# Loading the four gate weight slots through ScalarE's DMA queue instead of SyncE's

## The chip, the cores and the metric

The kernel runs on all eight cores of one Trainium2 chip (trn2): four cores on each of its two dies. Every core runs the same program on its own share of the data, and no core waits for another. The metric is the device time of the slowest core in microseconds (us), median of the runs made. A core has five instruction streams that matter here: TensorE (PE in the profile, with PEld for its weight loads), VectorE (DVE), ScalarE (ACT), GpSimd (POOL) and SyncE (SP). SyncE, ScalarE and GpSimd can each start DMA transfers; a transfer started by SyncE goes into SyncE's queue (q1 in the profile), one started by ScalarE into ScalarE's (q10), and both queues are served by the core's 16 DMA engines.

## The reference

One layer of a hybrid decoder over 8 prompts of 2048 positions (one per core) and 128 single-position samples (16 per core), model width 1024. Cut to what matters:

```python
h = _rmsnorm(x, norm_g)
z = h @ w_in                                   # 1024 -> 6144
a_val, a_gl, a_gate, b_u, b_v, b_gate = jnp.split(z, [...], axis=-1)
a_in = a_val * jax.nn.sigmoid(a_gl)
a_conv = _depthwise_conv_valid(concat(conv_buf, a_in), conv_w, conv_b)     # width 31
a_out = jax.nn.silu(_layernorm(a_conv, a_ln_g, a_ln_b)) * jax.nn.silu(a_gate)
vn = _layernorm(b_v, b_ln_g, b_ln_b)
b_out = b_u * _spatial_gate(vn, w_s, b_s) * jax.nn.silu(b_gate)
y = _rmsnorm(x + jnp.concatenate([a_out, b_out], axis=-1) @ w_out, final_g)
```

The change touches only how `x` and the columns of `w_in` that make `a_gate` arrive in the first microseconds.

## The kernel before

Each core holds its 2048 + 16 positions as 17 tiles of 128 rows (the last has 16). The program has no planner: each engine's list of instructions is written out by hand, and semaphores tie them together. Its stages, in TensorE's order: the start-up with the `a_gate` projection, the convolution branch, the `b_v` projection, eight heads of `b_gate` and `b_u` with the spatial matrices, and the output projection.

The start-up is what the change touches. For each tile `t` of x:

- SyncE loads it (`load_x(t)`, 512 KB, one row of 4 KB per partition) into one of eight buffers `xf`. The first eight need wait for nothing.
- ScalarE takes its mean square (`mean_square(t)`, L615), GpSimd raises that to the power -0.5 (L1243), VectorE multiplies (`x_apply(t)`, L843) to give the normalised tile `xh`.
- TensorE transposes it (`x_transposes(p)`, L356; part p = 0, 1, 2, 3 holds two tiles each, parts 4 and 5 hold four), and ScalarE and VectorE each copy half of the result to `xT` (`x_out(p)`, L625 and L858). Both halves of part 0 also need `vec`, 28 KB of norm weights.

The weights of `a_gate` come as four slots of 256 columns. `load_gate(s)` loads 1024 KB, one row of 8 KB per partition, to `wst`; VectorE casts it to bf16 (`weight_cast(s)`, L848) into `ring`. TensorE's `gate(s, p)` (L372) is the projection of part p with slot s, ScalarE's `gate(s, p)` (L640) its silu. TensorE's order at the start is

```python
warm(28); x_transposes(0); warm(8); gate(0, 0); warm(10); x_transposes(1)
gate(1, 0); gate(0, 1); gate(1, 1); x_transposes(2); warm(3)
gate(2, 0); gate(0, 2); gate(1, 2); gate(2, 1); gate(2, 2); gate(3, 0)
```

`warm(n)` is n matmuls on ones whose result nobody reads (L338). VectorE's order is x_apply(0), x_apply(1), weight_cast(0), x_out(0), x_apply(2), x_apply(3), weight_cast(1), x_out(1), x_apply(4), x_apply(5), weight_cast(2), x_out(2), weight_cast(3), x_apply(6), x_apply(7). ScalarE's stands in the code below (L753 on): mean squares 0 and 1, x_out(0), mean squares 2 and 3, gate(0, 0), x_out(1), mean squares 4 and 5. SyncE's stands at L1425 on: x0, x1, slot 0, x2, x3, slot 1, x4, x5, slot 2, slot 3, x6, x7, and then the tiles that wait for a free buffer.

Of the kernel before, what the change touches and what calls it, by code (L numbers as in the profile page):

```python
# [74 lines left out]
def bf16_of(tile):  # L75

    return tile[:].bitcast(BF16)


def tile_of(n):  # L80

    return n * 128, (128 if n < 16 else NS)


def build_program():
    nc = bass.Bass("TRN2", target_bir_lowering=False, dynamic_dma_scratch_size=8192)

    def din(name, shape):
        return nc.dram_tensor(name, list(shape), F32, kind="ExternalInput").ap()
# [7 lines left out]
    win_d = din("w_in", [24, 128, 2048])  # L97
# [18 lines left out]
    with es:  # L116
# [3 lines left out]
        def at(name, off, shape, dt):  # L120
            return nc.alloc_sbuf_tensor_at("s_" + name, list(shape), dt, offset=off)
# [13 lines left out]
        def sem(name):  # L135
            return es.enter_context(nc.semaphore(name))
# [36 lines left out]
        wst = at("wst", r3, [128, 4, 2048], F32)  # L173
# [59 lines left out]
        d_wst = [sem("d_wst%d" % i) for i in range(4)]  # L233
# [375 lines left out]
        def _(act):  # L609
            def mean_square(t):  # L610
                P = tile_of(t)[1]
                act.wait_ge(d_xf[t % 8], 16 * (t // 8 + 1))
                if t:
                    act.wait_ge(act_ss, t)
                act.activation(out=junk[0:P, :], in_=xf[0:P, t % 8, 0:D + 1], func=AF.Square, scale=1.0 / 32,  # L615
                               accum_out=xss[0:P, t:t + 1]).then_inc(act_ss, 1)

            def x_out(p):
                col, n, t0, nt = PARTS[p]
                act.wait_ge(pe_xt, t0 + nt)  # L620
                if p == 0:
                    act.wait_ge(d_vec, 16)
                bk = bf16_of(pairs.of["xt", p, 0])
                for k in range(4):
                    ins = act.activation(out=xT[:, k, col:col + n], in_=bk[:, k * n:(k + 1) * n], func=AF.Copy,  # L625
                                         scale=ng[:, k:k + 1])
                ins.then_inc(act_xt, 1)
# [9 lines left out]
            def gate(s, p):  # L637
                col, n = G_COLS[p]
                act.wait_ge(pe_g, G_ORDER.index((s, p)) + 1)
                act.activation(out=mixA[:, 2 * s:2 * s + 2, col:col + n],  # L640
                               in_=pairs.of["g", s, p][:].rearrange("p (a b) -> p a b", a=2)[:, :, 0:n],
                               func=AF.Silu).then_inc(act_sg, 1)
# [102 lines left out]
            def y_square(n):  # L745
                P = tile_of(O_ORDER[n])[1]
                act.wait_ge(dve_ya, n + 1)
                if n:
                    act.wait_ge(act_ys, n)
                act.activation(out=yjunk[0:P, :], in_=yb[0:P, n % 4, :], func=AF.Square,  # L750
                               accum_out=yss[0:P, n:n + 1]).then_inc(act_ys, 1)

            act.dma_start(out=vec[:], in_=vec_d).then_inc(d_vec, 16)  # L753
            act.wait_ge(pool_c, 3)
            act.activation(out=yss[:, 0:1], in_=mhalf[:, 0:1], func=AF.Silu)
            mean_square(0)
            mean_square(1)
            x_out(0)
            mean_square(2)
            mean_square(3)  # L760
            gate(0, 0)
            x_out(1)
            mean_square(4)
# [600 lines left out]
        def _(sp):  # L1364
            def load_x(t):
                P = tile_of(t)[1]
                if t >= 8:
                    sp.wait_ge(dve_xh, t - 7)
                sp.dma_start(out=xf[0:P, t % 8, 0:D], in_=x_d[t * 128:t * 128 + P, :] if t < 16 else xs_d).then_inc(  # L1369
                    d_xf[t % 8], 16)  # L1370

            def load_gate(s):
                sp.dma_start(out=wst[:, s, :], in_=win_d[s]).then_inc(d_wst[s], 16)

            def transpose_conv_in(c2, j):
                i = 2 * (c2 % 2) + j
                if j == 0:
                    sp.wait_ge(dve_x, x_count(c2, 7))
                    if c2 >= 2:
                        sp.wait_ge(pe_cv, 4 * (c2 - 2) + 4)  # L1380
                sp.dma_start_transpose(
                    out=XT[:, c2 % 2, 16 * j:16 * j + 16, 16:16 + NBK],
                    in_=X[:, c2 % 2, 16 * j:16 * j + 16, :].rearrange("p g x -> p (g x)")).then_inc(d_tr[i], 16)
# [40 lines left out]

            load_x(0)  # L1425
            load_x(1)
            load_gate(0)
            load_x(2)
            load_x(3)
            load_gate(1)  # L1430
            load_x(4)
            load_x(5)
            load_gate(2)
            load_gate(3)
            load_x(6)
            load_x(7)
            for t in range(8, 17):
# [25 lines left out]
            for j in range(4):  # L1463
                sp.dma_start(out=aS[:].rearrange("s (c j i) -> s c j i", j=4, i=64)[:, :, j, :],
                             in_=aS4[32 * j:32 * j + NS, :].rearrange("s (c i) -> s c i", i=64)).then_inc(d_as, 16)
# [110 lines left out]
```

## Time and profile before

| what | us |
|---|---|
| median of three timed runs (lowest, highest) | 517.85 (517.47, 517.88) |
| profiled execution: its own time | 515.83 |
| its span on the slowest core, core 2 (all cores: 512.0 to 514.3) | 514.3 |
| TensorE busy | 499.5 (97%) |
| TensorE weight loads | 300.6 (58%) |
| VectorE busy | 299.4 (58%) |
| ScalarE busy | 177.0 (34%) |
| GpSimd busy | 89.0 (17%) |
| chain that ended last | PE 90%, DMA 4% |

A span runs from a core's first instruction to its last; the execution's own time has 1.53 us more around it. TensorE is busy nearly throughout, but busy time includes the `warm` matmuls, which compute nothing. In a timeline row the first number is the start in us, the second the length, then engine, line, operation, tiles, how many instructions were merged; in brackets stands how long the engine had sat idle before and what released it.

### The profile page before, as it was taken

The page shows a single profiled execution, that of the slowest core. Times are in us where ns is not written, and L with a number is a line of the kernel's source. Part 1 is how long each engine was busy: PE and PEld are TensorE (multiplying, and loading weights), DVE is VectorE, ACT ScalarE, POOL GpSimd, SP SyncE. Part 2 cuts the span into 40 slices and gives each one's busy share as a digit, 9 for nine tenths or more (in the row PEclk, how much of TensorE's full clock was granted, in tenths as well). Part 3 has the DMA queues.
Part 4 walks back from the last instruction along what each step waited for, and adds up shares of the span by engine and source line. Part 5 has one row for each costly group of instructions (what it writes and reads, how often), then busy time and mean ns, then how long its engine had stood idle before and what let it go on. Part 6 is the DMA issues. An engine that isn't in the chain of part 4 may idle for free.

```text
span 514.3 us, 9188 instructions; the slowest of 8 cores (512.0 to 514.3 us)
## 1 busy us (share of the span) xinstructions
PE 499.5 (97%) x3309; PEld 300.6 (58%) x3339; DVE 299.4 (58%) x629; ACT 177.0 (34%) x257; POOL 89.0 (17%) x122
## 2 busy tenths in 40 slices
PE   7999999999999999999999999999999999999994
PEld 3679577666767767655544566555555444444443
DVE  1545336224585699867589788766765343334534
ACT  2768642111111111144234754547451111111112
POOL 2113111017054071031123100021000000000000
PEclk9999999999999999999999999999999999999999
DMA  7997958807244172350010679988422643334532
GB/s 205 332 330 220 209 154 126 186 19 138 47 84 84 32 112 56 73 94 13 1 52 11 119 103 133 157 117 148 76 35 65 196 149 138 142 114 164 190 143 83
DMA packets 49808, 62.39 MB, mean 121 GB/s; under 512 B 36059, under 2 KB 36619, under 8 KB 49219
## 3 DMA queue, kind: packets, MB, share of 16 engines
q1 hardware_dynamic: 43843, 45.30, 32.7%
q0 software_dynamic: 5632, 16.25, 20.1%
q8 instruction: 27, 0.44, 0.4%
q10 hardware_dynamic: 288, 0.24, 0.1%
q14 instruction: 18, 0.15, 0.1%
HBM read 60.16 MB, written 11.13 MB: 139 GB/s over the span
## 4 chain that ended last, share of the span: by engine, by line
PE 90%; DMA 4%; issue 2%; DVE 1%; ACT 1%; SPq 1%; POOLq 0%; DVEq 0%; ACTq 0%
PE pp L372 29%; PE pp L417 22%; PE pp L527 20%; PE pp L457 11%; PE pp L431 4%; DMA s_wst<-w_in 4%; PE pp L481 1%; PE pp L356 1%; SPq L1369 1%; PE pp L539 1%; PE pp L410 0%; PE pp L510 0%; ACT s_xT L633 0%; ACT s_Y L707 0%; DVE s_ring L848 0%
## 5 line engine op out<-in xcount | busy, mean ns | idle before, releaser
L372 PE MATMUL pp<-s_xT,s_ring 128*128 128x512 bf16 (+2 forms) x1071 | 170.6, 317 | 4.1 <-DVE s_xT L858 1.0
L372 PEld LDWEIGHTS pp<-s_xT,s_ring 128*128 128x128 bf16 x1088 | 105.0, 98 | 63.3 <-issue 4.9
L417 PE MATMUL pp<-s_ring,s_xT 128*128 128x512 bf16 x384 | 85.0, 380 | 0.0
L417 PEld LDWEIGHTS pp<-s_ring,s_xT 128*128 128x128 bf16 x384 | 54.5, 145 | 25.9
L527 PE MATMUL pp<-s_WO,s_mixA 128*128 128x512 bf16 x232 | 56.0, 379 | 0.5 <-issue 0.2
L651 ACT ACTIVATE s_th<-pp 128x512 f32<-128x512 f32 x32 | 19.1, 598 | 108.2 <-PE pp L417 108.2
L527 PE MATMUL pp<-s_WO,s_mixB 128*128 128x512 bf16 x238 | 56.3, 380 | 0.1
L879 DVE SCALAR_TENSOR_TENSOR s_X<-s_th,pp 128x256 bf16<-128x256 f32 x64 | 24.0, 415 | 48.1 <-ACT s_th L651 48.1
L750 ACT ACTIVATE s_yjunk<-s_yb 128x1024 bf16<-128x1024 f32 (+1 forms) x16 | 16.9, 1057 | 89.6 <-DVE s_yb L1075 89.6
L893 DVE TENSOR_SCALAR s_T<-s_Wl,s_M 128x384 bf16<-128x384 bf16 x128 | 41.9, 400 | 0.0
L1269 POOL TENSOR_SCALAR s_rowsf<-s_X 32x2048 f32<-32x2048 bf16 x6 | 32.3, 5376 | 47.6 <-DVE s_aS L874 47.3
L527 PEld LDWEIGHTS pp<-s_WO,s_mixB 128*128 128x128 bf16 x240 | 23.5, 98 | 28.3
L527 PEld LDWEIGHTS pp<-s_WO,s_mixA 128*128 128x128 bf16 x240 | 23.4, 98 | 28.1 <-issue 0.2
L701 ACT ACTIVATE s_sgb<-pp 128x512 f32<-128x512 f32 (+1 forms) x40 | 20.0, 509 | 51.1 <-PE pp L372 47.2
L1075 DVE TENSOR_TENSOR s_yb<-pp,s_yb 128x1024 f32<-128x1024 f32 x15 | 18.3, 1223 | 30.9 <-PE pp L527 30.9
L690 ACT ACTIVATE s_vhat<-pp,s_smv 128x1024 bf16<-128x1024 f32 x16 | 19.1, 1203 | 37.9 <-POOL s_smv L1337 37.9
L457 PE MATMUL pp<-s_ring,s_xT 128*128 128x512 bf16 x128 | 30.3, 380 | 0.0
L457 PE MATMUL pp<-s_vW,s_xT 128*128 128x512 bf16 x128 | 30.2, 379 | 0.0
L1243 POOL TENSOR_TENSOR s_smy<-s_smy,s_mhalf 128x1 f32<-128x1 f32 (+1 forms) x17 | 9.3, 548 | 117.8 <-DVE s_smy L1121 113.1
L977 DVE TENSOR_TENSOR s_ug<-pp,s_sgb 128x512 f32<-128x512 f32 (+1 forms) x40 | 23.2, 581 | 9.8 <-ACT s_sgb L701 9.6
L417 PE MATMUL pp<-s_vW,s_xT 128*128 128x512 bf16 x128 | 27.8, 380 | 0.0
L925 DVE BATCH_NORM_STATS2 s_smv<-pp 128x6 f32<-128x512 f32 x32 | 20.6, 686 | 11.9 <-PE pp L457 11.9
(136 smaller groups left out, 511.1 us busy)
## 6 DMA issues: line engine op xcount, KB each, us to landing
s_xf<-x SPq DMA_DIRECT2D x16, 512.0 KB, 15.9
s_ring<-w_in POOLq DMA_DIRECT2D x16, 512.0 KB, 7.4
s_yb<-x SPq DMA_DIRECT2D x16, 512.0 KB, 4.4
y<-s_yb SPq DMA_DIRECT2D x15, 512.0 KB, 2.9
s_wst<-w_in SPq DMA_DIRECT2D x4, 1024.0 KB, 17.8
s_WO<-w_out POOLq DMA_DIRECT2D x8, 512.0 KB, 8.9
s_vW<-w_in POOLq DMA_DIRECT2D x4, 512.0 KB, 10.8
s_st<-st SPq DMA_DIRECT2D x4, 480.0 KB, 12.3
```

The lines of the kernel that those rows point to most:

```text
L372: ins = pe.matmul(out=bk[:, j * 512:j * 512 + n], lhsT=ring[:, s, k, j * 128:(j + 1) * 128], rhs=xT[:, k, col:col + n], start=(k == 0), st ...
L417: ins = pe.matmul(out=bk[:, j * 512:(j + 1) * 512], lhsT=xT[:, k, 2 * u + j:SEQ:PH], rhs=w, start=(k == 0), stop=(k == 7))
L431: ins = pe.matmul(out=bk[:, g * 128:(g + 1) * 128].rearrange("p (c f) -> p c f", f=PH)[:, :, 0:n], lhsT=XT[:, c2 % 2, 8 * q + g, 16 - d:16 ...
L457: ins = pe.matmul(out=bk[0:P, half * 512:(half + 1) * 512], lhsT=xT[:, k, col:col + P], rhs=w, start=(k == 0), stop=(k == 7))
L527: ins = pe.matmul(out=bk[0:P, half * 512:(half + 1) * 512], lhsT=m[:, k % 8, col:col + P], rhs=WO[:, k, half * 512:(half + 1) * 512], star ...
L651: act.activation(out=th[:, n % 2, :, :], in_=bk[:].rearrange("p (a b) -> p a b", a=2)[:, :, 0:256], func=AF.Tanh, scale=0.5).then_inc(act_ ...
L701: act.activation(out=sgb[:, n % 2, 0:cols], in_=pairs.of["b", h, b][:, 0:cols], func=AF.Silu).then_inc(act_gb, 1)
L879: dve.scalar_tensor_tensor(out=X[:, c2 % 2, :, p * 8:(p + 1) * 8], in0=th[:, n % 2, j, :].rearrange("p (g c) -> p g c", c=8), scalar=1.0, ...
L893: ins = dve.tensor_scalar(out=T[:, i % 2, :, c, :], in0=Wl[:, c2 % 2, q * n:(q + 1) * n].rearrange("p (g l) -> p g l", l=LAGS), scalar1=M8 ...
L925: dve.bn_stats(out=vbn[0:P, t, 6 * half:6 * half + 6], in_=v[0:P, half * 512:(half + 1) * 512]).then_inc(dve_bn, 1)
L977: dve.tensor_tensor(out=ug[:, n % 2, 0:cols], in0=pairs.of["b", h, b][:, 512:512 + cols], in1=sgb[:, n % 2, 0:cols], op=ALU.mult).then_inc ...
L1269: pool.tensor_scalar(out=rowsf[96:128, :, :].rearrange("q p (g c) -> q g p c", c=8), in0=X[96:128, c2 % 2, 16 * j:16 * j + 16, :].rearrang ...
```

## The change

The four `load_gate` calls leave SyncE's list and go into ScalarE's: slot 0 ahead of `vec`, slot 1 behind `vec`, slot 2 behind ScalarE's copy of part 0, slot 3 behind mean square 3. SyncE's list then has x tiles alone, side by side with them.

```diff
+            def load_gate(s):
+                act.dma_start(out=wst[:, s, :], in_=win_d[s]).then_inc(d_wst[s], 16)
+
+            load_gate(0)
             act.dma_start(out=vec[:], in_=vec_d).then_inc(d_vec, 16)
+            load_gate(1)
             act.wait_ge(pool_c, 3)
             act.activation(out=yss[:, 0:1], in_=mhalf[:, 0:1], func=AF.Silu)
             mean_square(0)
             mean_square(1)
             x_out(0)
+            load_gate(2)
             mean_square(2)
             mean_square(3)
+            load_gate(3)
             gate(0, 0)
             x_out(1)
...
-            def load_gate(s):
-                sp.dma_start(out=wst[:, s, :], in_=win_d[s]).then_inc(d_wst[s], 16)
...
             load_x(0)
             load_x(1)
-            load_gate(0)
             load_x(2)
             load_x(3)
-            load_gate(1)
             load_x(4)
             load_x(5)
-            load_gate(2)
-            load_gate(3)
             load_x(6)
             load_x(7)
```

ScalarE's list at the program's start, before the change (`s_wst` is the gate slots' buffer, `s_xf` the x tiles, L625 the copy of part 0):

```order
L753 DMA s_vec<-vec 128x56
L755 ACTIVATE s_smy<-s_mhalf 128x1 [waits pool_c]
L615 ACTIVATE s_junk,s_smx<-s_xf 128x1025 [waits d_xf0]
L615 ACTIVATE s_junk,s_smx<-s_xf 128x1025 [waits d_xf1,act_ss]
L625 ACTIVATE s_xT<-pp,s_vec 128x256 [waits pe_xt,d_vec]
L625 ACTIVATE s_xT<-pp,s_vec 128x256 x3
L615 ACTIVATE s_junk,s_smx<-s_xf 128x1025 [waits d_xf2,act_ss]
L615 ACTIVATE s_junk,s_smx<-s_xf 128x1025 [waits d_xf3,act_ss]
L640 ACTIVATE s_mixA<-pp 128x2x256 [waits pe_g]
```

and the same place after it:

```order
L754 DMA s_wst<-w_in 128x2048
L757 DMA s_vec<-vec 128x56
L754 DMA s_wst<-w_in 128x2048
L760 ACTIVATE s_smy<-s_mhalf 128x1 [waits pool_c]
L615 ACTIVATE s_junk,s_smx<-s_xf 128x1025 [waits d_xf0]
L615 ACTIVATE s_junk,s_smx<-s_xf 128x1025 [waits d_xf1,act_ss]
L625 ACTIVATE s_xT<-pp,s_vec 128x256 [waits pe_xt,d_vec]
L625 ACTIVATE s_xT<-pp,s_vec 128x256 x3
L754 DMA s_wst<-w_in 128x2048
L615 ACTIVATE s_junk,s_smx<-s_xf 128x1025 [waits d_xf2,act_ss]
L615 ACTIVATE s_junk,s_smx<-s_xf 128x1025 [waits d_xf3,act_ss]
L754 DMA s_wst<-w_in 128x2048
```

Two of the four loads now stand between ScalarE's computing instructions; the other two stand at its very start.

SyncE's list at the program's start, before:

```order
L1369 DMA s_xf<-x 128x1024 x2
L1373 DMA s_wst<-w_in 128x2048
L1369 DMA s_xf<-x 128x1024 x2
L1373 DMA s_wst<-w_in 128x2048
L1369 DMA s_xf<-x 128x1024 x2
L1373 DMA s_wst<-w_in 128x2048 x2
L1369 DMA s_xf<-x 128x1024 x2
L1369 DMA s_xf<-x 128x1024 [waits dve_xh] x8
```

and after:

```order
L1376 DMA s_xf<-x 128x1024 x8
L1376 DMA s_xf<-x 128x1024 [waits dve_xh] x8
L1376 DMA s_xf<-xs 16x1024 [waits dve_xh]
L1439 DMA s_wsf<-wsT 128x1024
```

The eight x tiles that wait for nothing now follow each other. TensorE's and VectorE's lists keep their order.

## Rows read from the trace of the kernel before

**Rows 1.** The chain that ended last, core 2, in order of time: start, length, what

```profile
6.29 20.70 DMA s_wst<-w_in
...
28.46 10.64 PE pp L372 x96
```

**Rows 2.** Spans and granted clock of two of the cores

```profile
core 2: 514.3 us, clock 0.998
core 5: 513.9 us, clock 0.997
```

**Rows 3.** Timeline of TensorE on core 5

```profile
28.29 4.97 PE L372 MATMUL pp<-s_xT,s_ring 128*128 128x256 bf16 x44
```

**Rows 4.** Timeline of TensorE on core 2

```profile
2.23 8.48 PE L338 MATMUL pp<-s_ones 128*128 128x512 bf16 x28 [2.23 <-POOL s_sel L1288]
...
15.41 1.91 PE L372 MATMUL pp<-s_xT,s_ring 128*128 128x256 bf16 x16 [0.99 <-DVE s_xT L858]
17.15 2.34 PE L338 MATMUL pp<-s_ones 128*128 128x512 bf16 x10
19.33 1.05 PE L356 MATMUL pp<-s_ident,s_xh 128*128 128x128 bf16 x16
20.35 5.60 PE L372 MATMUL pp<-s_xT,s_ring 128*128 128x256 bf16 x48
25.79 1.06 PE L356 MATMUL pp<-s_ident,s_xh 128*128 128x128 bf16 x16
```

**Rows 5.** Timeline of ScalarE on core 2

```profile
9.23 1.06 ACT L615 ACTIVATE s_junk<-s_xf 128x1025 bf16<-128x1025 f32 x1 [0.96 <-DMA s_xf<-x]
...
12.84 1.57 ACT L625 ACTIVATE s_xT<-pp,s_vec 128x256 bf16<-128x256 bf16 x4 [2.46 <-PE pp L356]
14.46 1.06 ACT L615 ACTIVATE s_junk<-s_xf 128x1025 bf16<-128x1025 f32 x1
...
16.03 1.06 ACT L615 ACTIVATE s_junk<-s_xf 128x1025 bf16<-128x1025 f32 x1 [0.41 <-DMA s_xf<-x]
```

**Rows 6.** Timeline of VectorE on core 2

```profile
11.18 0.75 DVE L843 TENSOR_SCALAR s_xh<-s_xf,s_smx 128x1024 bf16<-128x1024 f32 x1 [1.35 <-POOL s_smx L1243]
13.00 1.23 DVE L848 CAST s_ring<-s_wst 128x2048 bf16<-128x2048 f32 x1 [1.07 <-DMA s_wst<-w_in]
...
17.97 0.75 DVE L843 TENSOR_SCALAR s_xh<-s_xf,s_smx 128x1024 bf16<-128x1024 f32 x1 [0.81 <-POOL s_smx L1243]
18.98 1.23 DVE L848 CAST s_ring<-s_wst 128x2048 bf16<-128x2048 f32 x1 [0.25 <-DMA s_wst<-w_in]
```

**Rows 7.** Timeline of VectorE on core 5

```profile
13.96 1.23 DVE L848 CAST s_ring<-s_wst 128x2048 bf16<-128x2048 f32 x1 [1.43 <-DMA s_wst<-w_in]
```

**Rows 8.** DMA queues on core 2 from 0 to 4 us: packets, MB, share

```profile
q1 hardware_dynamic: 83, 0.34, 36.9%
q10 hardware_dynamic: 51, 0.01, 1.4%
```

**Rows 9.** The same from 0 to 5 us

```profile
q1 hardware_dynamic: 121, 0.48, 45.2%
q10 hardware_dynamic: 89, 0.02, 1.8%
```

**Rows 10.** DMA packets on core 2 from 8 to 9.5 us

```profile
DMA packets 55, 0.43 MB, mean 287 GB/s; under 512 B 2, under 2 KB 2, under 8 KB 3
```

**Rows 11.** Busy time by stretch, core 2; at the end clock, DMA share, GB/s

```profile
2.00:4.00 2.00, 1.77 (x5) 0.69 (x6) 0.00 (x0) 1.49 (x2) 0.60 (x3) 1.00 0.77 176
24.00:34.00 10.00, 8.99 (x87) 7.70 (x87) 4.95 (x8) 5.74 (x14) 0.66 (x2) 1.00 1.00 338
```

**Rows 12.** The slots' DMA instructions on SyncE, core 2: ns min/median/max

```profile
L1373 SPq DMA_DIRECT2D s_wst<-w_in x4: 432/626/739, 2.0 to 6.9; - x4
```

**Rows 13.** Timeline of TensorE's weight loads on core 2, the first warm matmuls

```profile
5.60 0.15 PEld L338 LDWEIGHTS pp<-s_ones 128*128 128x128 bf16 x1 [0.28 <-issue]
...
6.84 3.37 PEld L338 LDWEIGHTS pp<-s_ones 128*128 128x128 bf16 x16 [0.25 <-issue]
```

## What the change does to the time: the prediction

> **What bounds the kernel now.** I read the chain that ended last first. Up to 84 us it names one long wait that is not TensorE's own: the transfer of a gate slot, on core 2 from 6.29 to 27.0 us, then its cast, then gate(2, 0) at 28.46 us [rows 1]; from there on the chain is nearly all matmuls. So the reader should ask when gate(2, 0) starts. The spans say what that start is worth: on core 2, 514.3 less 28.46 leaves 485.84 us; on core 5, 513.9 less 28.29 leaves 485.61 us [rows 1 to 3]. What follows gate(2, 0) takes the same time wherever it starts, so a microsecond lost or won at that start is one of the span.
>
> Ahead of it TensorE's timeline [rows 4] shows a loose line of short work: gate(0, 0) at 15.41, warm(10) at 17.15, transposes of part 1 at 19.33, three gates at 20.35, transposes of part 2 at 25.79. From gate(1, 0) the way to gate(2, 0) is 5.44 us of gates (25.79 less 20.35), 1.02 us of transposes (20.35 less 19.33) and three warm matmuls at 2.18 / 10, 0.65 us: 7.11 us. 20.35 plus 7.11 is 27.46, and the slot's cast made it 28.46: TensorE had only 1.00 us to spare here. Whatever delays gate(1, 0) by more than that delays the end.
>
> **How two queues share.** In the trace before, ScalarE's queue carried only vec, beside x0 on SyncE's. By 4 us SyncE's queue had finished 83 packets and ScalarE's 51; one microsecond later 121 and 89 [rows 8, 9]: 38 and 38, though the ones hold 4 KB and the others under 512 bytes. The queues take turns packet by packet, whatever a packet holds. A slot's packets are its 8 KB rows: 55 packets were 0.43 MB while slot 0 was moving [rows 10]. So a slot beside x tiles takes two bytes for each of theirs. The Trainium skill ("DMA: Bandwidth & Descriptors", "Queues, rings and completion order") has the same rule, turns at packet granularity, and under "Issuing engines are not separate DMA queues" adds that transfers of several engines interleave on the same 16 DMA engines and save only issue time. The trace agrees with the first; by the second nothing would be gained.
>
> **The change part by part.**
>
> *Slots 0 and 1 start at once.* Ahead of x1's last packet there stood 1.05 MB before (x0, x1). Now x0 is paired with slot 0 and x1 with the small packets of vec: 2.13 MB, which is what stood ahead of slot 0's last packet before. So x1 lands about when slot 0 landed: 13.0 us on core 2 [rows 6], 13.96 on core 5 [rows 7], in place of 9.23 on core 2 [rows 5]. If the queues shared bytes evenly, slot 0 and x1 would end together, with the same result. x3, with slot 1 now ahead of it, comes at 4.2 MB, where slot 1 came: 18.98 in place of 16.03. Bounds for x1 on core 2: not later than about 14, since no more bytes stand ahead; not earlier than 10.5, if the fill, which ran at 176 GB/s at first, ran at the later 338 from the start [rows 11]: 2.13 MB / 338 is 6.3 us from the first packets at about 2.2, and 2.0 us until it is seen: an estimate from slot 0, whose last byte, by the sum of the GB/s, moved at about 11 and was seen at 13.0. I take 13.0 and 13.96, the nearest rows.
>
> *The steps behind x1*, from x1's landing [rows 4 to 6]: 3.61 us to ScalarE's copy of part 0 (12.84 less 9.23); 1.62 us for that copy; then the new DMA instruction for slot 2, 0.63 us, the median on SyncE [rows 12] (bounds 0.43 and 1.1; before, this place cost nothing); then mean square 2, 1.16 us (16.03 less 14.46 less the 0.41 waited). Mean square 3 starts 7.02 us behind x1: 20.0 on core 2, when x3 has been there a microsecond, so it is ScalarE's own line that sets it. From its start to the end of x_apply(3) 2.69 us (17.97 + 0.75 less 16.03). VectorE then casts slot 1: 1.23 us, and 0.14 until TensorE starts (20.35 less 20.21). Sum: 7.02 + 2.69 + 1.37 = 11.08 us behind x1. gate(1, 0) starts at 24.1 on core 2 instead of 20.35.
>
> *gate(0, 0) and warm(10)* do not set this. x_apply(1) ends 2.70 us behind x1 (11.93 less 9.23), and from the start of slot 0's cast to gate(0, 0) it is 2.41 (15.41 less 13.00): 18.1 [rows 4 to 6]. With its 1.74 (17.15 less 15.41) and the 2.18 of warm(10) (19.33 less 17.15) TensorE is free at 22.0, while x_apply(3) ends at 22.7.
>
> *Slots 2 and 3 start late.* Slot 2 is issued at 18.2 and paired with what is left of x5 and x6: 1.57 MB at 338 GB/s is 4.7 us, with an estimated 1 us to start (SyncE's first instruction stands at 1.06, the first packets at about 2.2) and 2 to 3 to be seen it lands at about 27. It is needed 1.37 us ahead of gate(2, 0), at 29.8. If all of x5 to x7 went first it would be 30, still nearly hidden. Slot 3 is issued at about 21.5 and lands at about 32; gate(3, 0) comes five gates of 1.77 us behind gate(2, 0), at 40. Both cost nothing, and the old wait for slot 2 goes: its 1.00 us is inside the 7.11 way, which now starts late. Slot 3's issue on ScalarE lies in the wait for part 1's transposes. x4 to x7 are early enough: mean square 5 could start at 26.2 and x_apply(5) end at 28.9, ahead of the end of the three gates at 29.5.
>
> **Sum.** gate(2, 0) on core 2: 13.0 + 11.08 + 7.11 = 31.2, 2.7 us later; span 31.2 + 485.84 = 517.0. Core 5: 13.96 + 18.19 = 32.15; span 517.8, the slowest. Against 514.3 that is 3.5 us more. The profiled execution would take 515.83 + 3.5 = 519.3. The timed runs' median lies 2.0 us above the profiled time, so I put the same 3.5 on it: 521.3. What this measurement can tell from no change is about 0.2%, 1.04 us.
>
> **Rivals.**
>
> *TensorE's clock falls (22%).* TensorE now has nothing between the end of warm(28), 10.7, and the second half of part 0's transposes at about 15.9, except eight transposes. The first matmuls ran 0.43 us apart and, later ones 0.21 apart (3.37 / 16) [rows 4, 13], for 512 columns each: 1.2, then 2.4 GHz, though the granted clock reads 1.00 there [rows 11]. No row before shows such a pause, so none shows a fall. At 1.2 GHz warm(8) takes 3.4 us, and gate(0, 0) starts at 20.2; with warm(10) and part 1's transposes behind it gate(1, 0) starts at 25.2, 1.1 later; if gate(0, 0) also runs at 0.21 per 256 columns, 2.8 later. Times 522.4 to 524.1. The Trainium skill ("TensorE: Matmul & The Clock Gate", "Part 1: The HAM clock gate") says that half clock is the resting state and idleness brings it back; that speaks for this rival.
>
> *The second queue fills faster, in part (20%).* Slot 0's 8 KB packets moved at 287 GB/s [rows 10] when 4 KB ones had moved at 176 [rows 11]. With pairs of both, x1 could land at 12.1 on core 2, or at best near 11.3: 518.9 to 520.5.
>
> *Not slower (13%).* The slow fill of the first 8 us is a matter of too few packets in flight from one queue, and the second queue doubles them. The place is x1's landing, the price one for one: at the 10.5 above gate(2, 0) would start at 28.7 and the span be 514.5, time 518.1. It decides where x1 lands by 11.5 on the slowest core. For it: 176 against 338 GB/s. Against it: with vec beside x0 the first 4 us were as slow, and the DMA engines were already busy 0.77 of the time [rows 11].
>
> *The change does not put them side by side*: if SyncE's packets went first, x1 would keep its 9.2 and gate(0, 0) would wait for slot 0 instead, behind eight x tiles (4.2 MB and its own 1 MB, about 22 us). Rows 8 and 9 speak against it; counted with the forecast's 45%, as it is later too.
>
> **How the numbers follow.** The forecast holds 45% with an own range of 520.3 to 522.3. The range 518.4 to 523.6 takes in the partly faster fill and most of the clock's fall, and leaves out some 10% on either side. Slower by over 0.2% (above 518.9) are forecast, clock and nearly all of the partly faster fill less its low edge: 0.82. Of the 13% not slower most lie within 0.2%, with that edge 0.13; faster 0.05.
>
> **What would show it.** Right: on the slowest core x1's mean square starts at 12 to 14 us; gate(1, 0) waits for slot 1's cast, which waits for x_apply(3); no wait of VectorE for slots 2 and 3; gate(2, 0) at 31 to 32; span less that start 485.6 to 485.9. Wrong: x1's mean square ahead of 11.5, a gate(2, 0) that waits for slot 2, or warm matmuls 0.43 us apart behind 15 us (the clock).

## The result

| | before | after |
|---|---|---|
| median of six runs, us | 517.23 (516.62 to 517.88) | 521.14 (519.94 to 522.35) |
| ratio after / before, 95% interval | | 1.0074 (1.0057 to 1.0091) |
| profiled execution, its own time, us | 515.83 | 520.51 |
| span of the slowest core, us | 514.3, core 2 | 519.0, core 5 |

The changed kernel is slower: 3.9 us between the medians. Some runs of every kernel fall into a slower state, in which the cores of one die have a lower mean clock and take some 20 to 85 us more; the ratios leave these runs out. From here on "the landing of x1" is the start of its mean square, "g20" the start of gate(2, 0), and "the tail" the span less g20; all are read from the timelines of the cores:

| us | core 0 | 1 | 2 | 3 | 4 | 5 | 6 | 7 | mean |
|---|---|---|---|---|---|---|---|---|---|
| before: x1 lands | 9.02 | 7.32 | 9.23 | 6.93 | 7.57 | 9.82 | 9.54 | 6.63 | 8.26 |
| before: slot 0's cast starts | 12.74 | 11.65 | 13.00 | 11.24 | 11.42 | 13.96 | 12.80 | 11.13 | 12.24 |
| before: g20 | 27.55 | 26.77 | 28.46 | 26.41 | 27.06 | 28.29 | 27.98 | 26.92 | 27.43 |
| after: x1 lands | 11.65 | 13.20 | 11.41 | 12.79 | 11.89 | 12.56 | 12.71 | 11.79 | 12.25 |
| after: g20 | 30.03 | 32.52 | 30.04 | 31.55 | 31.60 | 32.04 | 31.09 | 30.42 | 31.16 |
| after: tail | 485.97 | 485.98 | 485.96 | 485.95 | 487.20 | 486.96 | 487.51 | 487.58 | |

x1 lands 4.0 us later on the mean, and g20 comes 3.7 us later. The tail is 485.95 to 485.98 on four cores, against 485.55 to 485.92 in the trace of before; on the other four it is 1.0 to 1.6 us longer.

The chain that ended last, on core 5 (start, length, what), where before the transfer of slot 2 stood [rows 1]:

```profile
1.52 10.91 DMA s_xf<-x
...
12.56 1.16 ACT s_junk L615 x2
...
14.51 0.76 DVE s_xh L850
...
15.41 1.01 PE pp L356 x8
16.42 3.41 PE pp L338 x8
19.83 2.19 PE pp L372 x16
22.02 2.17 PE pp L338 x10
24.19 0.89 PE pp L356 x16
25.09 1.75 PE pp L372 x16
```

The wait for a gate slot is gone from it. It begins with the transfer of an x tile (x1), goes through that tile's norm, and from 15.41 us on it is TensorE without a gap: eight transposes, warm(8), gate(0, 0), warm(10), the transposes of part 1, gate(1, 0). Two of its lengths are odd. TensorE's timeline on core 5:

```profile
12.71 0.61 PE L356 MATMUL pp<-s_ident,s_xh 128*128 128x128 bf16 x8 [1.93 <-DVE s_xh L850]
15.41 1.01 PE L356 MATMUL pp<-s_ident,s_xh 128*128 128x128 bf16 x8 [2.09 <-DVE s_xh L850]
16.21 3.62 PE L338 MATMUL pp<-s_ones 128*128 128x512 bf16 x8
19.63 2.39 PE L372 MATMUL pp<-s_xT,s_ring 128*128 128x256 bf16 x16
...
24.03 1.05 PE L356 MATMUL pp<-s_ident,s_xh 128*128 128x128 bf16 x16
24.92 1.91 PE L372 MATMUL pp<-s_xT,s_ring 128*128 128x256 bf16 x16
...
32.04 6.17 PE L372 MATMUL pp<-s_xT,s_ring 128*128 128x256 bf16 x55
```

The second group of eight transposes took 1.01 us and the first 0.61; the eight warm matmuls took 3.62 us, 0.45 each, where ten of them took 2.34 before [rows 4]; gate(0, 0) took 2.39 in place of 1.91. The stretches of core 5, whose last three columns are granted clock, DMA share and GB/s, say why:

```profile
12.00:14.00 2.00, 0.61 (x8) 0.46 (x8) 0.56 (x1) 1.15 (x2) 0.15 (x1) 0.94 1.07 320
14.00:16.00 2.00, 0.59 (x6) 0.62 (x7) 1.49 (x2) 0.00 (x0) 0.40 (x1) 0.50 1.03 317
...
18.00:20.00 2.00, 2.00 (x7) 0.81 (x6) 0.03 (x1) 1.91 (x4) 0.55 (x1) 0.50 0.98 365
...
22.00:24.00 2.00, 2.00 (x11) 0.88 (x9) 1.13 (x1) 0.60 (x1) 0.00 (x0) 1.00 0.94 344
```

From about 14 to 20 us the granted clock was 0.50, 1.2 GHz instead of 2.4. TensorE had ended warm(28) at 10.78, and up to 15.41 it did nothing but the eight short transposes. On all eight cores the mean granted clock of 10 to 20 us lay between 0.66 and 0.83; in the trace of before it was 1.00 on all.

ScalarE on core 5, with the new instruction for slot 2:

```profile
16.57 0.47 ACT L625 ACTIVATE s_xT<-pp,s_vec 128x256 bf16<-128x256 bf16 x1 [2.86 <-PE pp L356]
16.68 0.33 ACTq L754 DMA_DIRECT2D s_wst<-w_in  x1
16.94 1.20 ACT L625 ACTIVATE s_xT<-pp,s_vec 128x256 bf16<-128x256 bf16 x3
18.01 1.08 ACT L615 ACTIVATE s_junk<-s_xf 128x1025 bf16<-128x1025 f32 x1
```

The DMA instruction runs from 16.68 to 17.01, beside the copies of part 0, and mean square 2 starts 1.44 us behind the first copy. VectorE on core 5 ends x_apply(3) at 21.99 and casts slot 1 without a wait:

```profile
21.24 0.75 DVE L850 TENSOR_SCALAR s_xh<-s_xf,s_smx 128x1024 bf16<-128x1024 f32 x1 [0.51 <-POOL s_smx L1250]
21.91 1.22 DVE L855 CAST s_ring<-s_wst 128x2048 bf16<-128x2048 f32 x1
```

So gate(1, 0) could have begun at 23.3; it began at 24.92, since TensorE's own line ran late. The queues of core 5 from 4 to 5 us, then from 19 to 20, 20 to 21 and 21 to 22:

```profile
q10 hardware_dynamic: 29, 0.24, 66.4%
q1 hardware_dynamic: 31, 0.13, 38.1%
...
q1 hardware_dynamic: 101, 0.38, 99.5%
...
q1 hardware_dynamic: 90, 0.32, 92.8%
q10 hardware_dynamic: 5, 0.04, 16.6%
...
q10 hardware_dynamic: 27, 0.22, 68.3%
q1 hardware_dynamic: 30, 0.11, 32.1%
```

Where both queues have work they finish as many packets each, 29 and 31, 27 and 30, and ScalarE's moves twice the bytes. But slot 2, issued at 16.68, has its first packets between 20 and 21: 3.3 to 4.3 us later, most of which SyncE's queue goes alone.

### The profile page after: what moved, and what is told of

It reads as the page before. It is cut to its first block, busy times and chain, and to the rows that moved or that the text cites. A ratio compares the mean times of both kernels' runs of the same rounds, so it can differ in the third digit from the quotient of the medians.

```text
span 519.0 us, 9218 instructions; the slowest of 8 cores (516.0 to 519.0 us)
## 1 busy us (share of the span) xinstructions
PE 504.4 (97%) x3339; PEld 301.8 (58%) x3339; DVE 299.0 (58%) x629; ACT 176.9 (34%) x257; POOL 88.9 (17%) x122
## 3 DMA queue, kind: packets, MB, share of 16 engines
HBM read 60.16 MB, written 11.13 MB: 137 GB/s over the span
## 4 chain that ended last, share of the span: by engine, by line
PE 93%; DMA 2%; issue 1%; ACT 1%; DVE 1%; POOLq 0%; POOL 0%; SPq 0%; DVEq 0%; ACTq 0%
PE pp L372 31%; PE pp L417 21%; PE pp L527 20%; PE pp L457 11%; PE pp L431 4%; DMA s_xf<-x 2%; PE pp L356 1%; PE pp L481 1%; PE pp L338 1%; PE pp L539 1%; PE pp L410 0%; PE pp L510 0%; ACT s_xT L633 0%; ACT s_Y L707 0%; ACT s_junk L615 0%
## 5 line engine op out<-in xcount | busy, mean ns | idle before, releaser
L372 PE MATMUL pp<-s_xT,s_ring 128*128 128x512 bf16 (+2 forms) x1088 | 173.5, 319 | 1.3 <-DVE s_tm L996 0.7
L690 ACT ACTIVATE s_vhat<-pp,s_smv 128x1024 bf16<-128x1024 f32 x16 | 19.1, 1204 | 37.1 <-POOL s_smv L1344 37.1
L457 PE MATMUL pp<-s_ring,s_xT 128*128 128x512 bf16 x128 | 30.3, 379 | 0.0
L984 DVE TENSOR_TENSOR s_ug<-pp,s_sgb 128x512 f32<-128x512 f32 (+1 forms) x40 | 23.3, 582 | 10.1 <-ACT s_sgb L701 9.9
L850 DVE TENSOR_SCALAR s_xh<-s_xf,s_smx 128x1024 bf16<-128x1024 f32 (+1 forms) x17 | 12.5, 751 | 27.5 <-POOL s_smx L1250 27.5
```

Source lines behind the costliest of these rows:

```text
L372: ins = pe.matmul(out=bk[:, j * 512:j * 512 + n], lhsT=ring[:, s, k, j * 128:(j + 1) * 128], rhs=xT[:, k, col:col + n], start=(k == 0), st ...
L457: ins = pe.matmul(out=bk[0:P, half * 512:(half + 1) * 512], lhsT=xT[:, k, col:col + P], rhs=w, start=(k == 0), stop=(k == 7))
L690: act.activation(out=out, in_=pairs.of["v", t][:] if t < 16 else vrawS[:], func=AF.Identity, scale=vr[0:P, t:t + 1], bias=vnb[0:P, t:t + 1 ...
L984: dve.tensor_tensor(out=ug[:, n % 2, 0:cols], in0=pairs.of["b", h, b][:, 512:512 + cols], in1=sgb[:, n % 2, 0:cols], op=ALU.mult).then_inc ...
```

## The experiments

Eleven kernels ran, in three groups, each group on a chip of its own; a ratio is always to the kernel before on the same chip. The theory to be tested, A, is the prediction's: the byte order (slot 0 and x1 paired, slot 1 ahead of x3) makes the loss, with a share for the clock. The rival, B, puts the loss on the second queue itself.

**One queue, in the order of bytes that the two queues gave.** From the kernel before, SyncE's list alone is changed:

```diff
-            load_x(0); load_x(1); load_gate(0); load_x(2); load_x(3); load_gate(1)
-            load_x(4); load_x(5); load_gate(2); load_gate(3); load_x(6); load_x(7)
+            load_gate(0); load_x(0); load_x(1); load_gate(1); load_x(2); load_x(3)
+            load_x(4); load_x(5); load_gate(2); load_x(6); load_gate(3); load_x(7)
```

> All loads on SyncE's queue again, but in the order in which the two queues' packets went out: slot 0, x0, x1, slot 1, x2, x3, x4, x5, slot 2, x6, slot 3, x7. Theory A (what counts is how many bytes stand ahead of x1, 2.1 MB instead of 1.05): x1 lands at 11.5 to 13.5 us as in the changed kernel, TensorE pauses as long and its clock falls too, and the time is 520 to 522, some 3 to 4 us over the kernel before. Theory B (two queues side by side, or instructions on ScalarE, cost by themselves): with one queue the loss goes, 517 to 518.

519.26 us, ratio 1.0041 (1.0026 to 1.0056): a little under the 520 to 522 of theory A, well over the 517 to 518 of B. x1 landed at 10.7 to 13.1 us (mean 11.9), g20 was at 29.1 to 32.1 (mean 30.83; after: 31.16), the clock of 10 to 20 us 0.66 to 0.83, the tail 485.5 to 485.8. TensorE on core 1 shows the slow warm(8) and gate(0, 0) again, with no load on ScalarE's queue but vec:

```profile
16.02 3.62 PE L338 MATMUL pp<-s_ones 128*128 128x512 bf16 x8
19.43 2.63 PE L372 MATMUL pp<-s_xT,s_ring 128*128 128x256 bf16 x16
```

Two queues are not needed for this loss. Whether the rest, 1.0041 against 1.0074, belonged to the second queue or to other chips and runs stayed open here, and is taken up again below.

**Slots 0 and 1 through ScalarE's queue, but issued behind mean squares 0 and 1.** From the kernel after:

```diff
-            load_gate(0)
             act.dma_start(out=vec[:], in_=vec_d).then_inc(d_vec, 16)
-            load_gate(1)
...
             mean_square(0)
+            load_gate(0)
             mean_square(1)
+            load_gate(1)
```

> The slots stay on ScalarE's queue, but slot 0 is issued behind mean square 0 and slot 1 behind mean square 1, so that x0 and x1 have the DMA engines to themselves. Theory A: x1 lands at 7 to 10 us as before, no fall of TensorE's clock, the time is within 1.5 us of the kernel before (516 to 519). Theory B: ScalarE's queue costs the same wherever its loads stand, 520 to 522.

522.6 to 523.3 us, ratio 1.0113 (1.0096 to 1.013). Both theories missed. x1 came early again, as A said, at 8.97 us on core 1. But the slot came very late. ScalarE, VectorE and TensorE of core 1:

```profile
7.14 0.33 ACTq L754 DMA_DIRECT2D s_wst<-w_in  x1
...
17.99 1.23 DVE L855 CAST s_ring<-s_wst 128x2048 bf16<-128x2048 f32 x1 [6.32 <-DMA s_wst<-w_in]
...
20.40 3.42 PE L372 MATMUL pp<-s_xT,s_ring 128*128 128x256 bf16 x16 [6.24 <-DVE s_xT L865]
```

and the queues of core 1 from 10 to 11 and from 11 to 12 us:

```profile
q1 hardware_dynamic: 91, 0.32, 91.1%
...
q1 hardware_dynamic: 57, 0.21, 66.8%
q10 hardware_dynamic: 6, 0.05, 27.4%
```

Slot 0 was issued at 7.14 and no packet of it moved before 11, 3.9 to 4.9 us later: the same kind of delay as slot 2's in the kernel after. It landed at 18.0, 6.3 us later than on this core before (11.65). TensorE then paused for 6.24 us, and gate(0, 0) took 3.42 us, all at the half clock. Two explanations of the delay remained: a fixed start of a queue that has been quiet, or what the other queue had already been given.

**The same, with x2 held back.** One line more in SyncE's list:

```diff
             load_x(1)
+            sp.wait_ge(act_ss, 1)
             load_x(2)
```

> Slot 0 issued by ScalarE behind mean square 0 and slot 1 behind mean square 1, and SyncE waits for the end of mean square 0 before it issues x2. Theory (a transfer's first packet comes late because the other queue's transfers, issued earlier, are served first): with only x1 outstanding when slot 0 is issued, its first packets come within 2 us of the issue, not 4.2, and it lands 2 to 4 us earlier than 17.7, at 13.5 to 15.5. Rival (ScalarE's queue needs 4 us for its first packet at any load in mid-run): it still lands at 16.5 or later.

It ran once: 526.12 us (519.13 was the median of before there). ScalarE and VectorE of core 1:

```profile
7.23 0.33 ACTq L754 DMA_DIRECT2D s_wst<-w_in  x1
...
19.13 1.06 ACT L615 ACTIVATE s_junk<-s_xf 128x1025 bf16<-128x1025 f32 x1 [5.45 <-DMA s_xf<-x]
...
13.76 1.23 DVE L855 CAST s_ring<-s_wst 128x2048 bf16<-128x2048 f32 x1 [2.55 <-DMA s_wst<-w_in]
```

The queues of core 1 from 9 to 10 us, and from 12 to 13:

```profile
q10 hardware_dynamic: 16, 0.13, 93.8%
...
q10 hardware_dynamic: 39, 0.21, 66.6%
q1 hardware_dynamic: 25, 0.10, 42.7%
```

With only x0 and x1 in SyncE's queue, slot 0 had its first packets between 9 and 10 us, 1.8 to 2.8 us behind its issue instead of 3.9 to 4.9, and landed at 13.8 instead of 18.0. So more than a microsecond of the delay is the other queue's backlog: in these kernels a transfer issued in mid-run starts behind what the other queue has already been given, though the two take turns once both are moving. By what mechanism it is held back was not found. It works the other way round too: x2, issued when mean square 0 was done at 8.3, had its first packets after 12 us, now behind slot 0's, and mean square 2 waited until 19.13. The kernel is slower than all others (g20 30.3 to 36.5): a transfer held back costs its own start again.

**Forty-six warm matmuls instead of 28**, all else as in the kernel after. This closes TensorE's pause from 10.8 us on:

```diff
-            warm(28)
+            warm(46)
```

> The changed kernel with warm(46) in place of warm(28), 18 matmuls more on ones, about 3.9 us. Theory A (the fall of the clock is a second cost of 1 to 1.8 us beside x1's lateness): the granted clock stays 1.00 between 14 and 20 us, warm(8) takes 1.7 to 1.9 us instead of 3.4, gate(2, 0) starts 1 to 2 us earlier, the time is 519 to 520. Rival (x1's landing alone sets gate(2, 0), the clock only fills waits): unchanged at 521.

518.73 us, ratio 1.0033 (1.0018 to 1.0049), against 1.0074 of after on its own chip. The stretch of core 5 from 14 to 16 us, and its warm(8) and gate(0, 0):

```profile
14.00:16.00 2.00, 1.82 (x22) 1.22 (x20) 1.36 (x2) 0.00 (x0) 0.53 (x1) 1.00 1.08 293
```

```profile
15.98 1.90 PE L338 MATMUL pp<-s_ones 128*128 128x512 bf16 x8
18.11 1.91 PE L372 MATMUL pp<-s_xT,s_ring 128*128 128x256 bf16 x16 [0.23 <-ACT s_xT L625]
```

The granted clock stayed at 1.00 on all cores. g20 was 17.4 us behind x1 on most of them, 17.40 on core 5 (30.09 less 12.69), where after had 18.4 to 19.7 and 18.91 on the mean. Over the seven cores other than core 2 it is 17.49, so the clock's fall is 1.4 us of the delay of g20 on the mean, and 2.1 us on core 5 (19.48 less 17.40). The rest of the 3.7 us, 2.3, is x1's lateness: g20 comes 17.49 us behind x1 with the clock at 1.00, where before it came 19.17 (27.43 less 8.26), and 4.0 less 1.7 is 2.3. On core 2 a new wait took its place:

```profile
27.25 1.06 ACT L615 ACTIVATE s_junk<-s_xf 128x1025 bf16<-128x1025 f32 x1 [1.87 <-DMA s_xf<-x]
```

Mean square 5 waits 1.87 us for x5, beside which slots 2 and 3 now move: 1.29 MB of them and 0.66 MB of x from 20 to 26 us on that core. In the kernel after, no core waits for x5: TensorE's late line makes mean square 5 late anyway.

**Slots 2 and 3 back in SyncE's queue**, where they stood before; slots 0 and 1 stay with ScalarE. From the kernel after:

```diff
             x_out(0)
-            load_gate(2)
...
             mean_square(3)
-            load_gate(3)
...
             load_x(5)
+            load_gate(2)
+            load_gate(3)
             load_x(6)
```

> Only slots 0 and 1 on ScalarE's queue, at the start; slots 2 and 3 on SyncE's behind x5 as in the kernel before. If slots 0 and 1 carry the whole loss: 520.5 to 521.5, as the changed kernel. If the two instructions between ScalarE's activations, or slots 2 and 3 beside x5 to x7, cost something too: clearly less than the changed kernel, by 0.5 us or more.

520.62 us, ratio 1.0066 (1.0051 to 1.0081): as after, within the intervals. g20 29.2 to 32.0. Slots 0 and 1 carry the loss, as far as this measurement can tell.

**Each slot in two transfers of half rows**, so that its packets hold 4 KB like those of x. From the kernel after:

```diff
-                act.dma_start(out=wst[:, s, :], in_=win_d[s]).then_inc(d_wst[s], 16)
+                act.dma_start(out=wst[:, s, 0:1024], in_=win_d[s][:, 0:1024]).then_inc(d_wst[s], 16)
+                act.dma_start(out=wst[:, s, 1024:2048], in_=win_d[s][:, 1024:2048]).then_inc(d_wst[s], 16)
...
-                dve.wait_ge(d_wst[s], 16)
+                dve.wait_ge(d_wst[s], 32)
```

> The changed kernel with each slot loaded in two transfers of half a row, so that a slot's packet holds 4 KB, as an x tile's, in place of 8. Theory A (the two queues take turns packet by packet, whatever a packet holds): x0 is paired with half of slot 0 alone, 1.05 MB instead of 1.57, and lands 1.0 to 2.0 us earlier than in the changed kernel (7.3 to 8.5 us in place of 8.9 to 10.3); x1, with 2.1 MB ahead of it either way, lands within 0.7 us of its 11.4 to 13.2. Rival (they share bytes evenly): x0 does not move. Time 519.5 to 521.5 either way.

The queues of core 0 from 4 to 5 us:

```profile
q10 hardware_dynamic: 21, 0.09, 67.9%
q1 hardware_dynamic: 21, 0.09, 28.3%
```

Twenty-one packets each, and now the bytes are equal too. x0 landed at 7.99 us on the mean instead of 9.62, as theory A said. The turns go by packets. x1 landed at 11.2 instead of 12.25, 1.0 us earlier where the theory allowed 0.7; why is not shown. The time of this single run (522.16 us; 519.13 for before) says little: four cores of one die had tails of 488.4 to 488.6.

**One queue and 46 warm matmuls**, the first kernel and the third together:

> One queue, in the order slot 0, x0, x1, slot 1, x2 to x5, slot 2, x6, slot 3, x7, with warm(46) in place of warm(28). This is x1's lateness alone, without the clock's fall and without slot 2 beside x5. Theory: the granted clock stays 1.00 up to 20 us, x1 lands near 12.5, gate(2, 0) starts 18.2 less the 0.6 of the dropped instruction, 17.6 us behind it, at 29.5 to 30.2 on the slowest core; the loss against the kernel before is 1.2 to 2 us (517.8 to 519), less than the 2.2 us of the same order with warm(28). Rival (the clock costs nothing): same as with warm(28), 519.3.

520.62 us, ratio 1.0042 (1.002 to 1.0065), where the same order with warm(28) had 1.0041: no gain in the time, which is what the rival said. g20 was 30.04 on the mean, 0.8 us earlier than with warm(28). It is less than the 1.4 for two reasons. On four cores x2, which stands behind slot 1 in the one queue, lands at 17.7 to 18.5 us and mean square 2 waits 0.6 to 1.1 us for it. On core 2, where x1 landed at 10.87, the warm matmuls themselves ran until 15.31, 1.7 us past the end of x_apply(1). And the tails took the 0.8 back: 486.2 to 486.5 on cores 4 to 7, against 485.5 to 485.8 with warm(28), so that the mean span of these four cores is 516.2 in both. Cores 0 to 3 had tails of 488.2 to 489.1 us and set the time; a kernel with all its loads where they were before had 488.0 to 488.1 there (the next one).

**Before, with x6 held until slot 2 has landed**, to see whether the wait that the change was to remove can be had more cheaply:

```diff
             load_gate(3)
+            sp.wait_ge(d_wst[2], 16)
             load_x(6)
```

> The kernel before, with SyncE waiting for slot 2's landing before it issues x6. Theory (what bounds the kernel before is slot 2's landing, and packets of x6 and later that run ahead on some DMA engines take bandwidth from its last ones): slot 2 lands 0.5 to 1.5 us earlier, gate(2, 0) starts up to 1.0 us earlier, the time falls by 0.3 to 1.0 us; x6 and x7 land at about 32, just in time. Rival: slot 2's landing is set by its own DMA engines and does not move, and x6 and x7 come late: no change or 0.5 to 3 us slower.

517.97 us, ratio 0.999 (0.9968 to 1.0012): no change. g20 26.2 to 28.4. Two cores:

```profile
core 0: 514.7 us, clock 0.990
...
core 5: 513.1 us, clock 0.998
```

The tails were 488.0 to 488.1 on cores 0 to 3 and 485.6 on cores 4 to 7, in a kernel that has no slot on ScalarE's queue. These long tails are a stretch from about 36 to 51 us in which the four cores have a granted clock of 0.81, 2.4 to 2.5 us of tail for 15 us of it. They do not need the change: in 22 of the 23 runs of the kernel before on this chip, cores 0 to 3 took 513.9 to 520.4 us at mean clocks of 0.980 to 0.993, cores 4 to 7 took 511.5 to 514.4 us at 0.996 to 0.999.

**After, one queue, and slots 0 and 1 with 46 warm matmuls, side by side on a third chip.** The first is the kernel after, the second the one-queue kernel, both unchanged; the third is the kernel with slots 2 and 3 back, with warm(46).

> The changed kernel once more, to stand beside the one-queue order on the same chip. The open question is whether two queues cost something beyond the order of the bytes: in its first measurement it was 1.0074 times the kernel before, the one-queue order on another chip 1.0041. If that gap was the short drops of the granted clock to 0.81, which fell on some cores of one die and not on others, then here both have the same ratio within 0.001, between 1.004 and 1.0075. If two queues cost by themselves, this one lies 1 to 2 us above the one-queue order again.

> The one-queue order (slot 0, x0, x1, slot 1, x2 to x5, slot 2, x6, slot 3, x7 on SyncE's queue) beside the changed kernel on the same chip. Bytes alone: gate(2, 0) at 29 to 32 us on the eight cores, mean 30.8 against 31.2, time within 0.5 us of the changed kernel. Two queues cost by themselves: 1 to 2 us below the changed kernel.

> Slots 0 and 1 at the start of ScalarE's queue, slots 2 and 3 on SyncE's behind x5, and warm(46) in place of warm(28). It takes both side costs away, the clock's fall and slot 2 beside x5, and leaves x1's lateness. Theory: granted clock 1.00 from 10 to 20 us, gate(2, 0) 17.4 us behind x1's landing on every core, at 28.9 to 30.5; no core waits for x5 (as core 2 did with warm(46) alone, until 27.25); 1.2 to 1.8 us faster than the changed kernel in the same call, still 1.5 to 2.5 us slower than the kernel before.

| | us | ratio (95% interval) | x1, mean | g20, mean | tails |
|---|---|---|---|---|---|
| after | 519.70 | 1.0076 (1.0048 to 1.0104) | 12.17 | 31.12 | 485.9 to 486.0 |
| one queue | 519.31 | 1.0071 (1.0047 to 1.0095) | 12.08 | 30.90 | 485.6 to 486.1 |
| slots 0 and 1, warm(46) | 519.11 | 1.0065 (1.0045 to 1.0085) | 12.07 | 29.74 | 486.3 to 488.4 |

After and one queue agree: rival B, which put them 1 to 2 us apart, is out. Between their g20 lie 0.2 us, between their medians 0.4, less than the intervals can tell from nothing. One core of after, core 6, kept its clock at 1.00 here, and its g20 came 17.59 us behind x1 (28.94 less 11.35): a control inside the same kernel, with 28 warm matmuls. Its stretch from 16 to 18 us, in which the other seven cores had 0.50:

```profile
16.00:18.00 2.00, 1.77 (x14) 1.18 (x14) 0.23 (x1) 1.62 (x4) 0.00 (x0) 1.00 0.92 274
```

In the third kernel the clock of the start stayed at 1.00 on every core and g20 came 1.4 us earlier, as theory A said. It came 17.4 to 17.8 us behind x1 on seven cores; on core 6 it was 18.46, since the 46 warm matmuls lasted until 15.18 there and x_apply(1) had ended at 14.21. Only 0.6 us of the 1.4 reached the time, where 1.2 to 1.8 were expected. Its spans:

```profile
core 0: 515.7 us, clock 0.998
...
core 6: 518.3 us, clock 0.998
```

Core 6 started gate(2, 0) at 29.97 and still ended at 518.3, a tail of 488.3, though its mean clock is no lower than core 0's. Part of it lies in the `b_v` stage, where TensorE waited 1.3 us for the activations of L690 and core 0 did not. Its other tails, 486.3 to 487.1 and 488.4 on core 7, are longer than those of one queue too. Why the tails of this kernel are longer was not found; it stays open.

## Why the prediction was right, and where it was not

The time (521.14 against 521.3), the sign, and the main step came as forecast: x1 lands about when slot 0 landed, and the end follows the start of gate(2, 0). A second cost, the clock's, was left out of the sum. So the close agreement of the sum is partly luck. On the core that set the end, core 5:

| step | predicted | measured |
|---|---|---|
| x1 lands | 13.96 | 12.56 |
| from there to gate(1, 0) | 11.08 | 12.36 |
| from there to gate(2, 0) | 7.11 | 7.12 |
| tail | 485.6 | 486.96 |
| span | 517.8 | 519.0 |

- *How two queues share: right.* 29 and 31 packets, 27 and 30; with 4 KB packets on both sides 21 and 21. Of the two rules of the Trainium skill weighed in the prediction ("DMA: Bandwidth & Descriptors"), the one on turns at packet granularity ("Queues, rings and completion order") was borne out once both queues were moving, and so was the one by which transfers of several engines only interleave ("Issuing engines are not separate DMA queues"): one queue in that order took the same time (1.0071 and 1.0076).
- *x1 lands when slot 0 landed: right on the mean* (12.25 against 12.24), 1.4 us too late for core 5. Which cores are early changes from run to run, so one core's old landing is a poor forecast of its new one; the mean is a good one. By 10 us 1.89 MB had moved on core 5 and 1.88 before; over the eight cores the mean was 2.09 against 2.00, with less than before on two. So no general faster fill is to be seen, and that rival is out for the loss. Core 2 is the exception: 2.36 against 1.87 MB, and x1 at 11.41, where the forecast had 13.0 and the rival 11.3 to 12.1.
- *The 0.63 us for the new DMA instruction: wrong, it was nothing.* ScalarE's queue works beside ScalarE's computing: 0.33 us at 16.68, under the copies. With the clock at 1.00, g20 came about 17.4 to 17.6 us behind x1, where the sum had 18.19; without the 0.63 it would have been 17.56.
- *gate(0, 0) and warm(10) do not set it: wrong.* VectorE was ready for gate(1, 0) at 23.3, 10.7 us behind x1, and TensorE's line came 1.6 us later. This is the clock: the forecast left it at 2.4 GHz and gave its fall 22%, and it fell on all eight cores. Its price, 1.4 us on the mean and 2.1 on core 5, lies inside the rival's 1.1 to 2.8. The mechanism that the rival named is what happened, as well as the forecast's. The Trainium skill's sentence that idleness brings back the half clock ("TensorE: Matmul & The Clock Gate", "Part 1: The HAM clock gate") agrees with the trace: 0.50 from about 14 us, behind a gap that held eight short transposes; it should have outweighed the argument that no row of before shows a fall, since no row of before had such a gap.
- *Slots 2 and 3: no cost, right, but not for the reason given.* The first packets came 3.3 to 4.3 us behind the issue, not 1. VectorE waited for no slot on core 5. With the clock held up, the kernel with all slots and warm(46) shows what was near: x5 beside slots 2 and 3 comes 1.87 us late on one core.
- *The tail: taken as fixed, and it was not.* Core 5's 486.96 and the up to 487.58 of its neighbours weren't foreseen. On core 5 a stretch at 354 to 359 us had a granted clock of 0.82 with TensorE fully busy in it and ahead of it:

```profile
354.00:359.00 5.00, 5.00 (x29) 2.09 (x27) 3.61 (x8) 1.99 (x5) 0.70 (x1) 0.82 1.07 165
```

On cores 6 and 7 there were two such stretches, about 39 to 44 and 60 to 64 us. The kernel with x6 held shows that they come without the change too.

In sum: x1 1.4 us too late in the forecast, the way behind it 1.3 us too short, and the tail 1.35 us too short. Two of the three cancelled; the third is hidden in the 2.0 us that the prediction put on top for the timed runs, which in after lie only 0.6 us above the profiled one.

## What to carry to other kernels

A second queue is not a second pipe: where the DMA engines are already busy, ask what order of bytes the two queues give together, and who waits for the tile that now shares its turns with packets twice as large. Ahead of a move that delays the first real work, look at what TensorE does in the new gap; if it would idle there, price its matmuls at half clock, or fill the gap. And a load issued in mid-run should be reckoned from the backlog of the other queues, not from an idle start.

## What the runs showed of the hardware

- A transfer issued while another queue was full had its first packets 3.3 to 4.9 us later (slot 2 of after: issued 16.68, first packets between 20 and 21; slot 0 issued at 7.14: between 11 and 12). With the other queue held back it took 1.8 to 2.8 us (issued 7.23, first packets between 9 and 10).
- Queues take turns packet for packet also where one's packets are 8 KB and the other's 4 KB: 29 to 31 packets, 0.24 to 0.13 MB.
- Behind the gap of core 5, from 10.78 to 15.41 with 0.61 us of transposes in it, TensorE ran at 1.2 GHz for about 6 us; over the cores that cost 1.4 us. On core 6 of the repeated kernel, with a gap much alike (10.08 to 14.20, again with 0.61 us of transposes), the granted clock stayed at 1.00.
- Stretches at 0.81 of the clock fall on two cores of a die or on all four in the middle of full work: 5 us on cores 4 and 5 of after add 1.0 us to the span, 15 us on cores 0 to 3 of the kernel with x6 held add 2.4 to 2.5.
